# A two-layer hybrid decoder trunk on 8 cores: five edits to the start, the norms, the head loop, the banded stage and the second feed-forward

### What is the reference?

```python
for i in range(2):                       # layer 0: latent attention, layer 1: banded attention
    mod = (silu(c) @ ada_w[i] + ada_b[i])[:, None, :]
    sh_m, sc_m, g_m, sh_f, sc_f, g_f = split(mod, 6, axis=-1)
    h = x * (1.0 + sc_m) + sh_m
    y = mla_mixer(h, ...) if i == 0 else swa_mixer(h, ...)
    x = layer_norm(alpha * x + g_m * y, ln_mix_g[i], ln_mix_b[i])
    h = x * (1.0 + sc_f) + sh_f
    y = (silu(h @ w_gate[i]) * (h @ w_up[i])) @ w_down[i]
    x = layer_norm(alpha * x + g_f * y, ln_ffn_g[i], ln_ffn_b[i])
# mla_mixer: lat = h @ w_in; q, k, v from RMS-normed latents (384 and 256 wide), 8 heads of 128+64,
#   rotary key shared by the heads, dense causal softmax, @ w_o
# swa_mixer: 16 query heads on 4 key heads of 64, window 128, one sink per head, @ w_o + b_o
```

### What was edited?

The five edits are these. At the start, each sum takes four row blocks of both vectors at once (512 columns wide, one accumulator) where it took eight row blocks of one vector (256 wide, two accumulators); its loads are split in the same way; the rotary angles are computed by VectorE ahead of the first sum, where GpSimd computed them; and eight filler products stand around the first fold. In the head loop ScalarE and VectorE evict the transposed probabilities of block 1 before half a key tile. After each norm the modulated columns are rounded and subtracted in four quarters, with waits to match. In the banded stage `gate_weights(3)` comes after the work on the last key head's probabilities. In the second feed-forward the second gate and up tile of each block is split before its down tile by other conditions, and that of block 1 ahead of the wait for the first products.

```diff
-        ada0 = [at(f"ada0_{k}", [P, KC, HB], F32, 24 + 8 * k) for k in range(4)]
-        acc01 = at("acc01", [P, 2, 2, 2, HB], F32, 56)
+        ada0 = [at(f"ada0_{k}", [P, KC // 2, 2, HB], F32, 24 + 8 * k) for k in range(4)]
+        acc01 = at("acc01", [P, 2, 2 * HB], F32, 56)
...
             def load_ada01(j):
-                for v in range(2):
-                    q = 2 * j + v
+                for part in range(2):
+                    q = 2 * j + part
                     if q >= 4:
                         sp.wait_ge(sums_ok, q - 3)
-                    sp.dma_start(ada0[q % 4][:], A["ada_w"][0, v, :, :, j * HB:(j + 1) * HB].rearrange("k p n -> p k n"))\
-                        .then_inc(ada0_in[q % 4], 16)
+                    rows = slice(KC // 2 * part, KC // 2 * (part + 1))
+                    for v in range(2):
+                        sp.dma_start(ada0[q % 4][:, :, v, :],
+                                     A["ada_w"][0, v, rows, :, j * HB:(j + 1) * HB].rearrange("k p n -> p k n"))\
+                            .then_inc(ada0_in[q % 4], 16)
...
+            def warm_up(count):
+                for _ in range(count):
+                    pe.matmul(ps[:, 3, 0:2 * P], ident32[:], trig[:, 0:2].rearrange("p r a f -> p (r a f)"), start=True, stop=True,
+                              skip_group_check=True)
...
+            warm_up(3)
             h_fold(0)
+            warm_up(5)
...
-                    if b == 0:
-                        pe.wait_ge(ht_split[t], 4 * layer + 1 + k)
                     need_w(w_gu[b][k])
                     out = ps[:, 4 + n % 3, :]
                     for c in range(4):
+                        if b == 0 and c % 2 == 0:
+                            pe.wait_ge(ht_split[t], 8 * layer + 2 * k + c // 2 + 1)
...
-                    pe.wait_ge((cols_ok[0], cols1_ok)[k], (2, 3)[k])
                 for c in chunks:
+                    if i == 0 and c % 2 == 0:
+                        pe.wait_ge((cols_ok[0], cols1_ok)[k], (2, 4)[k] + c // 2 + 1)
...
             for h in range(HEADS + 1):
+                if h:
+                    round_probs(1, h - 1)
+                if h + 1 < HEADS:
+                    dense_out(("K", h + 1, 0))
                 if h < HEADS:
                     exponentials(0, h)
-                if h + 1 < HEADS:
-                    dense_out(("K", h + 1, 0))
-                if h:
-                    round_probs(1, h - 1)
                 if h + 1 < HEADS:
                     dense_out(("K", h + 1, 1))
...
             def round_ht(t, s, bank):
 
-                act.wait_ge(cols_ok[t], s + 1)
-                act.activation(ht_hi[:, t, 0:4, :], h_cols[t][:, 0:4, :], ACT.Copy).then_inc(ht_round[t], 1)
+                for q in range(2):
+                    act.wait_ge(cols_ok[t], 2 * s + q + 1)
+                    act.activation(ht_hi[:, t, 2 * q:2 * q + 2, :], h_cols[t][:, 2 * q:2 * q + 2, :], ACT.Copy)\
+                        .then_inc(ht_round[t], 1)
...
                 act.wait_ge(ht_mm[t], 2 * s + 2)
-                for c in range(4, KC):
-                    ins = act.activation(h_cols[t][:, c, :], ps[:, bank + 1, tok(c % 4)], ACT.Identity,
-                                         scale=mod_cols[:, s, 0, c:c + 1], bias=mod_cols[:, s, 1, c:c + 1])
-                ins.then_inc(cols1_ok, 1)
-                act.wait_ge(cols1_ok, 2 * s + t + 1)
-                act.activation(ht_hi[:, t, 4:KC, :], h_cols[t][:, 4:KC, :], ACT.Copy).then_inc(ht_round[t], 1)
+                for q in range(2, 4):
+                    for c in range(2 * q, 2 * q + 2):
+                        ins = act.activation(h_cols[t][:, c, :], ps[:, bank + 1, tok(c % 4)], ACT.Identity,
+                                             scale=mod_cols[:, s, 0, c:c + 1], bias=mod_cols[:, s, 1, c:c + 1])
+                    ins.then_inc(cols1_ok, 1)
+                    act.wait_ge(cols1_ok, 2 * (2 * s + t) + q - 1)
+                    act.activation(ht_hi[:, t, 2 * q:2 * q + 2, :], h_cols[t][:, 2 * q:2 * q + 2, :], ACT.Copy)\
+                        .then_inc(ht_round[t], 1)
...
+                    if layer and b == 0:
+                        split(WT["w_gu", 1, 1, 1])
...
                     else:
+                        if 0 < b < NF - 1:
+                            split(WT["w_gu", 1, b + 1, 1])
                         if b + 1 < NF:
-                            split(WT["w_gu", 1, b + 1, 1])
                             split(WT["w_dn", 1, b])
...
+            def angles():
+                own(dve.tensor_copy(pos_f[:], pos_i[:]))
...
+                dve.tensor_scalar(ang[:], ang[:], 3.1415925, -3.1415925, ALU.min, ALU.max).then_inc(ang_ok, 1)
+
...
+            def h_sums(j, part):
+
+                q = 2 * j + part
+                dve.wait_ge(ada0_in[q % 4], 32 * (q // 4 + 1))
+                total = acc01[:, j % 2, :]
+                if part:
+                    dve.wait_ge(sums_ok, q)
+                elif j >= 2:
                     dve.wait_ge(fold0_mm, j - 1)
-                for kc in range(KC):
-                    src, total = ada0[q % 4][:, kc, :], acc01[:, j % 2, v, kc % 2, :]
-                    if kc < 2:
-                        own.tick(dve.tensor_scalar(total, src, cond[:, kc:kc + 1], None, ALU.mult))
-                        continue
-                    own.wait(1)
-                    own.tick(dve.scalar_tensor_tensor(total, src, cond[:, kc:kc + 1], total, ALU.mult, ALU.add))
-                own.wait()
-                dve.tensor_tensor(acc01[:, j % 2, v, 0, :], acc01[:, j % 2, v, 0, :], acc01[:, j % 2, v, 1, :], ALU.add)\
-                    .then_inc(sums_ok, 1)
+                for k in range(KC // 2):
+                    src = ada0[q % 4][:, k].rearrange("p v n -> p (v n)")
+                    scale = cond[:, KC // 2 * part + k:KC // 2 * part + k + 1]
+                    if k + part:
+                        ins = dve.scalar_tensor_tensor(total, src, scale, total, ALU.mult, ALU.add)
+                    else:
+                        ins = dve.tensor_scalar(total, src, scale, None, ALU.mult)
+                    if k < KC // 2 - 1:
+                        own(ins)
+                ins.then_inc(sums_ok, 1)
...
+            dve.wait_ge(pos_in, 16 * 3)
+            angles()
             dve.wait_ge(cond_ok, 1)
...
                     maxima(0, h)
+                if h:
+                    split_probs(1, h - 1)
                 if h + 1 < HEADS:
                     dense_out(("K", h + 1, 0))
                 if h < HEADS:
                     inverses(0, h)
-                if h:
-                    split_probs(1, h - 1)
                 if h + 1 < HEADS:
                     dense_out(("K", h + 1, 1))
...
+                def rest(q):
+                    dve.wait_ge(ht_round[t], 4 * s + q + 1)
+                    dve.tensor_tensor(ht_lo[:, t, 2 * q:2 * q + 2, :], h_cols[t][:, 2 * q:2 * q + 2, :],
+                                      ht_hi[:, t, 2 * q:2 * q + 2, :].bitcast(F32), ALU.subtract).then_inc(ht_split[t], 1)
+
                 for c in range(4):
                     ins = dve.tensor_scalar(h_cols[t][:, c, :], ps[:, bank, tok(c)], mod_cols[:, s, 0, c:c + 1],
                                             mod_cols[:, s, 1, c:c + 1], ALU.mult, ALU.add)
-                ins.then_inc(cols_ok[t], 1)
-                for i in range(2):
-                    dve.wait_ge(ht_round[t], 2 * s + i + 1)
-                    dve.tensor_tensor(ht_lo[:, t, 4 * i:4 * i + 4, :], h_cols[t][:, 4 * i:4 * i + 4, :],
-                                      ht_hi[:, t, 4 * i:4 * i + 4, :].bitcast(F32), ALU.subtract).then_inc(ht_split[t], 1)
+                    if c % 2:
+                        ins.then_inc(cols_ok[t], 1)
+                for q in range(4):
+                    rest(q)
...
             window_maxima(3)
             gate_weights(2)
             window_scale(2)
-            gate_weights(3)
             window_inverses(3)
             window_own(3)
+            gate_weights(3)
             window_scale(3)
```

More of the change, by code:

```diff
@@ L394, in load_w @@
                 elif place == RING:
-                    sp.wait_ge(ht_split[1], 4)
+                    sp.wait_ge(ht_split[1], 8)
                 elif place == RING + 1:
@@ L403, in load_w @@
                 sp.dma_start(land[place][:, 0:width], src).then_inc(w_in[place], 16)
-            sp.dma_start(cond_in[:], A["cond"]).then_inc(c_in, 16)
             for dst, name in ((pos_i, "pos"), (freq, "freq"), (consts_in, "consts")):
                 sp.dma_start(dst[:], A[name]).then_inc(pos_in, 16)
+            sp.dma_start(cond_in[:], A["cond"]).then_inc(c_in, 16)
             def load_ada01(j):
-                for v in range(2):
-                    q = 2 * j + v
+                for part in range(2):
+                    q = 2 * j + part
                     if q >= 4:
                         sp.wait_ge(sums_ok, q - 3)
```

(50 more changed lines are left out.)

### What does the profiler show before the change?

The page is one execution under the profiler, slowest core; times in us unless marked ns, Lnnn a source line. Parts: engine busy times, 40 slices in busy tenths (PEclk is TensorE's granted clock), DMA queues, the critical chain, the costliest instruction groups (busy, mean ns, idle before and its releaser), DMA issues.

```text
span 656.8 us, 8114 instructions; the slowest of 8 cores (649.8 to 656.8 us)
## 1 busy us (share of the span) xinstructions
PE 598.7 (91%) x3049; PEld 488.1 (74%) x3049; DVE 494.8 (75%) x622; ACT 312.6 (48%) x429; POOL 184.3 (28%) x188
## 2 busy tenths in 40 slices
PE   0798998999999899899999999999899989999993
PEld 0587887888889788687778778887675647777872
DVE  3998575676766787687988888977785745999886
ACT  1744545655555554344333444424215426777671
POOL 8200164979798832311111121110000000000000
PEclk9999989999999999899999999999899979999998
DMA  7999732343543583599999999996879931799970
GB/s 196 290 312 304 231 125 86 129 160 129 174 130 115 192 275 111 167 309 341 325 328 316 325 320 307 326 338 216 289 223 239 240 146 64 244 338 341 342 271 32
DMA packets 42102, 153.48 MB, mean 234 GB/s; under 512 B 4256, under 2 KB 16576, under 8 KB 32080
## 3 DMA queue, kind: packets, MB, share of 16 engines
q1 hardware_dynamic: 33488, 123.25, 58.0%
q0 software_dynamic: 8576, 29.73, 14.2%
HBM read 152.44 MB, written 0.52 MB: 233 GB/s over the span
## 4 chain that ended last, share of the span: by engine, by line
PE 61%; DVE 16%; DMA 12%; issue 5%; ACT 5%; SPq 0%; DVEq 0%; ACTq 0%
PE ps L496 16%; PE ps L498 15%; PE ps L497 15%; DMA ada_raw<-in_ada_w 4%; DVE w_lo L1417 4%; DMA wo<-in_w_o 3%; DMA w_raw<-in_w_gu 3%; DVE acc L1443 2%; PE ps L686 2%; ACT w_hi L1070 2%; PE ps L757 1%; DMA ada<-in_ada_w 1%; PE ps L673 1%; PE ps L992 1%; PE ps L911 1%
## 5 line engine op out<-in xcount | busy, mean ns | idle before, releaser
L1417 DVE TENSOR_TENSOR w_lo<-w_raw,w_hi 128x2048 fp32r<-128x2048 f32 (+1 forms) x77 | 178.9, 2337 | 22.6 <-ACT w_hi L1070 22.0
L1070 ACT ACTIVATE w_hi<-w_raw 128x2048 fp32r<-128x2048 f32 (+1 forms) x77 | 145.7, 1897 | 30.8 <-PE ps L498 13.5
L496 PE MATMUL ps<-w_hi,ht_hi 128*128 128x512 f32 x280 | 114.6, 409 | 4.2 <-DVE ht_lo L1691 2.5
L498 PE MATMUL ps<-w_hi,ht_lo 128*128 128x512 f32 x280 | 110.3, 394 | 0.0
L497 PE MATMUL ps<-w_lo,ht_hi 128*128 128x512 f32 x280 | 109.7, 392 | 0.0
L1995 POOL TENSOR_TENSOR acc<-acc,ada_raw 128x1024 f32<-128x1024 f32 x32 | 78.4, 2451 | 8.7 <-DMA acc<-in_ada_b 6.4
L496 PEld LDWEIGHTS ps<-w_hi,ht_hi 128*128 128x128 f32 x280 | 52.9, 189 | 15.9 <-DVE ht_lo L1691 2.9
L2015 POOL DMA_DIRECT2D ada_raw<-in_ada_w x48 | 25.9, 539 | 132.3 <-DVE acc L1735 77.7
L498 PEld LDWEIGHTS ps<-w_hi,ht_lo 128*128 128x128 f32 x280 | 52.8, 189 | 11.9
L497 PEld LDWEIGHTS ps<-w_lo,ht_hi 128*128 128x128 f32 x280 | 53.0, 189 | 10.7 <-issue 0.7
L496 PE MATMUL ps<-w_hi,ft_hi 128*128 128x512 f32 x128 | 52.0, 407 | 7.4 <-DVE ft_lo L1719 4.6
(11 more groups left out here) (293 smaller groups left out, 1258.7 us busy)
## 6 DMA issues: line engine op xcount, KB each, us to landing
w_raw<-in_w_gu SPq DMA_DIRECT2D x44, 1024.0 KB, 9.7
ada_raw<-in_ada_w POOLq DMA_DIRECT2D x48, 512.0 KB, 8.7
w_raw<-in_w_dn SPq DMA_DIRECT2D x22, 1024.0 KB, 9.9
ada_raw<-in_ada_w SPq DMA_DIRECT2D x32, 512.0 KB, 3.9
ada<-in_ada_w SPq DMA_DIRECT2D x8, 1024.0 KB, 14.3
w_raw<-in_w_qkv SPq DMA_DIRECT2D x5, 1024.0 KB, 6.8
w_raw<-in_w_o SPq DMA_DIRECT2D x4, 1024.0 KB, 6.5
wo<-in_w_o SPq DMA_DIRECT2D x4, 1024.0 KB, 20.6
```

Of the source, the lines that this page charges most:

```text
L496: pe.matmul(out, stat[0], mov[0], start=first, stop=False, skip_group_check=True)
L498: return pe.matmul(out, stat[1], mov[0], start=False, stop=last, skip_group_check=True)
L1070: act.activation(w_hi[SLOT[n]][:, 0:width], land[LAND[n]][:, 0:width], ACT.Copy).then_inc(w_rounded, 1)
L1417: dve.tensor_tensor(w_lo[SLOT[n]][:, 0:width], land[LAND[n]][:, 0:width], w_hi[SLOT[n]][:, 0:width].bitcast(F32), ALU.subtract).then_inc(w ...
```

### What were the times without the change?

| | |
|---|---|
| time, median of 3 runs | 659.27 us (656.03 to 736.67) |
| profiled execution, time and span | 658.62 us, span 656.8 us |
| PE, DVE, ACT, POOL busy in the span | 598.7, 494.8, 312.6, 184.3 us |
| DMA moved | 153.48 MB, mean 234 GB/s |
| a 128x1024 float32 multiply-add of VectorE (L1735) | 1283 ns |
| a 128x256 closing addition of VectorE (L1445) | 0.42 us |
| PE busy from 340 to 450 us (first feed-forward) | 110.0 of 110 us |
| VectorE's first sum begins | 10.89 us |

### Faster or slower?

Faster: a run takes 1.4% less time than it did.

The changed kernel took 651.32 us (median of four runs, 646.8 to 653.77) for 659.49 us before (median of four). One of the four runs before, of 736.67 us, fell in a slower state of the chip, and the ratio is taken without it. The ratio is 0.9856 with a 95% interval of 0.9809 to 0.9902, so the kernel is faster by about 9.5 us (0.0144 x 659.49; the medians differ by 8.2), and by less than 2% at the middle of the interval. Its profiled execution took 646.8 us and was the fastest of the four, so differences of the two spans say somewhat more than the runs do.

What follows compares the result with a forecast made beforehand. TensorE was taken to bound the kernel, leaving 58 us of idle time to win. Terms of 5 + 2.5 + 2.5 + 1.5 + 0.5 = 12 us, less about 1, gave 11: from about 658 to 647 us, range 641 to 653.

Steps and rivals of the forecast that it cites:

- TensorE bounds it and only its idle time can be won: Whole kernel: TensorE is busy 598.7 of 656.8 us, no edit removes a product, so only 58 us idle can be won.
- The start was to give 5 us: Start, up to the input projection: wide sums, split loads, moved angles and filler were counted at 5 us.
- The first product was to come 4 us earlier: Start: TensorE's first three-pass product, at 25.26 us before, was to come about 4 us earlier.
- the filler ahead of it would avoid some slow products: Start: filler products ahead of the first input product were to avoid some slow products; no separate size given.
- The size of a sum: Start, VectorE: 0.64 us per 512-column sum, eight making 5.2 us against about 7 before, in each of four rounds.
- The floor under it: Start: with DMA at a share of 1.00 and 305 GB/s, the last round waits for data, so 5 us was taken.
- The head loop was to give 2.5 us: Head loop: of the 4.9 us wait ahead of the weighted values, 2.5 us was to be won.
- The way to a slower time that was named: Head loop: block 0's exponentials late, 3 us in each of eight heads, 671 us; slower by over 2% had chance 0.02.
- The banded stage was to give 2.5 us: Banded stage: the wait, at longest 2.4 of 2.9 us, was to go with the moved weights, giving 2.5 us.
- The norms were to give 1.5 us: Norms: the 2.5 us wait for modulated columns was to shrink by about 1 us, two other norms giving 0.5 us.
- the second feed-forward 0.5: Second feed-forward: 0.5 us was to be won.
- 1 us was to be given back in the first feed-forward: First feed-forward: about 1 us of the gain was to be lost where DMA runs nearly full.

### Why the total came out near and its parts did not

**The main cause.** The kernel is faster, ratio 0.9856 (about 9.5 us), because TensorE stands idle less behind the evictions and splits of ScalarE and VectorE in the head loop, the banded stage, the norms and the second feed-forward. Each was run alone against the kernel before: moving the scaling of the last w_o tile behind the probabilities gave 0.9924, the quarters of the norms with the new split order of the second feed-forward 0.9944, the new order of evictions in the head loop 0.9938; the intervals of all three end below 1. The rebuilt start alone gave nothing that the runs can tell from zero: 0.998, with an interval of 0.9939 to 1.0022.

**TensorE bounds it and only its idle time can be won: right in the main, with a term left out.** Its idle time fell from 58.1 to 46.3 us. Its busy time is 598.7 us in both profiles, but 5.0 us of that after are the new filler products, so the others took 5.0 us less. Two groups in the banded stage, which had run at the lower level of the clock behind a wait, account for 3.3 us of it (17.1 to 15.4 and 9.3 to 7.7). The prediction priced waits only.

**The start was to give 5 us: wrong.** The first product was to come 4 us earlier and came 2.3 us earlier (23.0 for 25.3 us). That the filler ahead of it would avoid some slow products came true on seven of the eight cores. Two steps failed.
- The size of a sum. A sum over 512 columns was taken as half of the 1283 ns of one over 1024, 0.64 us, and so was to save about 1.8 us in a round of eight. It takes 0.752 us (median) and comes every 0.78 us, as each waits for the one before. A round of eight costs 5.95 us (2.84 + 3.11) where the old round of sixteen short ones cost 6.89 (3.45 + 3.44): 0.9 us saved. The Trainium skill, VectorE: DVE Perf Modes, section on the TRN2 errata, says that an operation from SBUF pays a fixed cost per instruction. The traces agree: 0.479 us for 256 columns, 0.752 for 512, 1.283 for 1024, so 256 more columns add 0.27 us to a fixed part of about 0.2 us, and half of 1283 ns takes only half of a part that every operation pays in full.
- The floor under it. DMA ran at a share of 1.00 and 305 GB/s in this stretch, and of some 7 us in four rounds 5 were still counted on. A round of loads is 2,048 KB of ada_w, 704 of w_in and 1,024 of x, 3.87 million bytes; at 305 GB/s that is 12.7 us, and the rounds before already took 12.4 us (36.33 to 48.74 to 61.14 us, the modulation of h). With the start changed, VectorE stood 3.5 us ahead of the third block on the slowest core, waiting for x, which landed at 36.9 us, and the products behind that wait ran at the lower level of the clock (0.50 between 40 and 44 us). Taking the later ada_w loads away moved the last input product of the changed kernel from 74.2 to 70.5 us, and that of the kernel before not at all (74.3 to 74.2). By the Trainium skill, DMA: Bandwidth & Descriptors, section Specifications, a core gets at most about 358 GB/s from HBM; the 289 to 305 GB/s here stand under that, with a DMA share of 0.98 to 1.00.

**The head loop was to give 2.5 us, of TensorE's 4.9 us wait ahead of the weighted values: right in kind, too small.** The stage fell by 5.8 us (3.9 in the scores, 1.9 in the tail behind the last), more than the whole wait of 4.9 us read on one core: in another profile of the same loop that wait was 6.0 us, and smaller waits and the tail behind the last scores went with it. The way to a slower time that was named, late exponentials of block 0 at 3 us a head, did not come about: with the head loop's edit alone no wait of TensorE for them appears.

**The banded stage was to give 2.5 us, the wait at the scaling of the last w_o tile: right in kind, too small.** The median fell from 37.5 to 33.8 us, and with the banded edit alone to 32.3. The wait was read rightly (2.4 us at longest on that core, 1.2 to 3.1 on the eight), but it was priced alone. On that core the next two groups of products took 3.53 and 3.73 us where they take 1.89 and 1.94 without the wait, so it cost some 5.8 us (2.4 + 1.6 + 1.8, an estimate from these rows). It also varies: other profiles without the edit had medians of 33.9 to 35.8 us with single cores up to 41.2, VectorE stood 3.0 us at the transfer of w_o in one profile and 5.2 in another, and the slowest core sets the time.

**The norms were to give 1.5 us, of which 1 at the first norm, and the second feed-forward 0.5: too small for the feed-forward, and at the lower end of what the norm gave.** With these two edits alone the first norm's stretch took 18.2 us, 1.0 to 2.6 less than the medians without them (19.2 to 20.8), and the second feed-forward 93.3 us for 96.0. Of this second stage the prediction had read no row; a wait of 1.7 us for one split tile stood in it before, and went.

**1 us was to be given back in the first feed-forward, at its loads: wrong place.** The first feed-forward, from its first transposes to the first query product, took 196.9 us for 197.3. It went back earlier, in the output projection: from the last scale product to the first norm's transposes took 20.0 us (up to 23.7 on a core) for 19.2, and 20.6 with the head loop's edit alone. On the four cores where the stretch grew, VectorE waited 2.2 to 2.8 us for the rows of x that the residual adds. SyncE issues them behind loads that GpSimd's 32 sums of ada_w release, and these sums end where they ended before, while the head loop ends earlier. That this is what takes it back is read from the chains of waits (on one core the chain runs through the sums, on the slowest it begins with the issue behind the head loop's last product), and from the run without the later loads at the start, in which the stage began 3.8 us earlier still and took 25.8 us; no run shortened GpSimd's work or moved this load alone.

So the forecast of 647 us (1.9% under the median of 659.27, not 1.8) lay 4 us under the measured 651.32. That it lay so near is in part luck, two errors that offset each other: the start's 5 us were counted and did not exist, and the other terms, 7 us in the sum, measured more. The parts alone add to 2.1% (0.6 + 0.2 + 0.8 + 0.6) for 1.4% together. Part of the gap is what the output projection took back; the intervals are too wide to say how much.

### What carries over to other kernels?

When an engine sets the pace and the transfers beside it are full as well, work out the time per round of both: here 12.4 us of VectorE stood on about 12.7 us of loads at the measured rate, so a faster sum could win little. Look for operations that stand in an in-order queue behind a wait of another engine's data while their own data is there: moving such groups, with no work removed, gave most of the gain. Price a wait of TensorE together with the products behind it, which can run at half rate: here a wait of 2.4 us cost some 5.8. And price it from all the cores, as a wait for a transfer varies between them and the slowest sets the time.

### What did the runs show of the hardware that was not expected?

- With filler products ahead of it the input projection began at the full clock on seven of the eight cores. In the kernel before, 7 to 12 products of 512 columns came every 0.43 us at the start of the input projection on every core. In the changed kernel none did on seven cores, whose TensorE had stood 0.7 to 1.85 us ahead of the first product; on the slowest it had stood 1.89 us, the first six came every 0.23 to 0.30 us, and the next eight, from 23.86 us on, every 0.43 us, with a granted clock of 0.59 between 24 and 28 us, mostly the lower of the two levels (1.2 of 2.4 GHz). What the filler won went back in the third block, behind the wait for x.
- A wait of TensorE is followed by slow products even late in the kernel: behind 2.42 us of standing in the banded stage, sixteen short products took 3.53 us for 1.89 and four of 512 columns 3.73 us for 1.94.
- In the slow stretch before (25 to 29 us) the granted clock is shown as 1.00 although the products came every 0.43 us. The spacing of the products says more there than that column.
- Issuing a transfer while earlier ones are still under way can hold the issuing engine: the eight loads of ada_w that the changed kernel issued between 10.8 and 32.5 us took 8.91 and 9.64 us of SyncE for four each, where the first four, from 2.6 us on, took 2.40.
